# An MLP stage that takes its block products in two phases, up first and down second, with hidden blocks and their differences kept in DRAM

### Which function is being tuned?

```python
# every layer: x = x + MLP(RMSNorm(x)),  D_MODEL = 1024, D_FF = 4096
h = rmsnorm(x, g) @ w_up            # (1088, 4096): 1024 prompt + 64 sample tokens
h = jnp.maximum(h, 0) ** 2
x = x + h @ w_down                  # (1088, 1024)
```

### What does the change do?

`mlp_fourteen` takes the place of `mlp_seven`. A stage has two phases. A job is now a pair (s, m): s is a set, 0 to 31, and m one of the seven products.

*Up phase* (s = 1 to 15, set 0 plain as before). The seven products of a set accumulate in PSUM so that four hidden blocks come out: h11 (products 1, 2), h12 (6 and 3), h22 (5 and 7) and h21 (4). They run in the order 1, then product 4 of the set before, 2, 5, 6, 3, 7. A block is copied out by ACT (`first`), added to and passed through ReLU by DVE (`more`, `hidden`) and squared by ACT. Then DVE makes four differences t1 to t4 (`first_difference`, `next_differences`, `last_difference`). The seven results are the data operands of the later down products and are stored in a DRAM tensor, `hidden_rows`, 272 KB each.

*Down phase* (s = 16 to 31). Two hidden sets (512 rows) make one 2 x 2 block product again, also done in seven, for output tiles in two passes p = 0, 1. SP loads the operands of a pair from DRAM, 544 KB each, into the buffers that x and its sums have left; ACT makes their high (`operand_high`), DVE their low (`operand_low`), once for both passes. Each down product is two halves of 12 matmuls, each added to xT by DVE (`added`).

*Weights.* In both phases a set needs four sums or differences (s1 to s4) and seven highs and lows. s3 and s2 are written in place over the loaded blocks, and POOL makes a sum directly before the low that uses it. The blocks of two sets lie in `raw` and in a new buffer `rawn` with a piece of UH. The diagonal for the row scale moves from DVE (one op) to ACT (nine).

```diff
-    order, slot_of = "2543167", (0, 2, 1, 3)
+    order, slot_of = "1563724", (0, 2, 1, 3)
+    top = G - 1
+    for s in range(1, 2 * G):
+        sequence = "125637" if s < G else "1256374" if s == 2 * G - 1 else order
+        late = [(s - 1, "4")] if 1 < s <= G else []
+        jobs += [(s, "1")] + late + [(s, m) for m in sequence[1:]]
+    parked = {"1": "h11", "2": "h21", "3": "h22", "5": "t1", "6": "t2", "7": "h12", "4": "t4"}
...
+    for q in range(Q):
+        for y, m in enumerate(order):
+            turn_at.setdefault(at_job[(top, m)] + 3 if q == 0 else at_job[(G + 2 * q - 2, "1")] + 6 + y, []).append((q, m))
...
         @block_.sync
...
+            for s in range(1, top + 1):
+                if s == top:
+                    load_operand(0, "2")
+                store(s, "1")
+                if s == top:
+                    load_operand(0, "5")
+                need(pool_, ("low", (s, "4")))
+                load_weights(s + 2)
...
         @block_.tensor
...
+            def up(s, m):
+                need(pool_, ("low", (s, m)))
...
+                elif m in "637":
+                    need(act_, ("first", s, {"6": "h11", "3": "h22", "7": "h12"}[m]))
+                else:
+                    need(dve_, ("more", s, "h22"))
...
+            def downward(d, m):
+                q, p = d // 2, d % 2
+                need(pool_, ("low", (G + d, m)))
+                if p == 0:
+                    need(dve_, ("operand_low", q, m))
+                w = [slot((G + d, m), half).rearrange("p (k n) -> p k n", k=2) for half in (0, 1)]
+                for i in (0, 1):
+                    need(dve_, room(d, m, i))
...
         @block_.scalar
...
+            for j, (s, m) in enumerate(jobs):
+                if s < G and m in "156":
+                    first(s, m)
+                if j + 4 < len(jobs):
+                    high_of(jobs[j + 4])
+                if s < G and m in "3724":
+                    square(s, {"3": "h12", "7": "h22", "2": "h11", "4": "h21"}[m])
+                for q, mm in turns(j):
+                    operand_high(q, mm)
...
         @block_.gpsimd
...
+            for s, m in jobs:
+                if m == "5":
+                    s1(s)
+                if m == "6":
+                    s3(s)
+                    s2(s)
+                if m == "3":
+                    s4(s)
+                low_of((s, m))
...
         @block_.vector
...
+                else:
+                    added(d, m, 0)
+                    added(d, m, 1)
+                if m == "7" and s < G:
+                    first_difference(s)
+                if m == "1" and 1 < s <= G:
+                    next_differences(s - 1)
+                if (m == "2" and 1 < s < G) or (s, m) == (G, "5"):
+                    last_difference(s - 1)
+                for q, mm in turns(j - 1):
+                    operand_low(q, mm)
...
-                    mlp_seven(pr, I, layer, ps, W, wslots, rawd, xT, x, hidden, row[:], gcols[:, 1 + 2 * layer],
+                    mlp_fourteen(pr, I, layer, ps, W, wslots, rawn, hid, xT, x, hidden, row[:], gcols[:, 1 + 2 * layer],
```

More of the change, by code:

```diff
@@ new lines, in _ @@
+            for m in order:
+                load_operand(1, m)
+            for d in range(2 * Q):
+                q, p = d // 2, d % 2
+                again = p == 1 and q + 2 < Q
+                for m in "1563" if again else "":
+                    load_operand(q + 2, m)
+                if d + 2 < 2 * Q:
+                    need(pool_, ("low", (G + d, "4")))
+                    load_weights(G + d + 2)
+                for m in "724" if again else "":
+                    load_operand(q + 2, m)
@@ L2219, in _ @@
+                for y in range(8):
+                    sp.wait_ge(s_[f"stored{y}"], 32)
         @block_.tensor
@@ L2460, in _ @@
[L2460 to L2467 removed]
+            high_of(jobs[0])
@@ new lines, in operand_low, with lower @@
+            def operand_low(q, m):
+                hi, lo = pair(m, q % 2)
+                need(act_, ("operand_high", q, m))
+                step(("operand_low", q, m), V.tensor_tensor(r32(lo), lo, r32(hi), ALU.subtract))
+            def lower(n, t):
+                c = slice(hw * t, hw * t + hw)
+                need(act_, ("scaled", n, t))
+                y = down.index((n, t))
+                dve.wait_ge(s_[f"stored{y % 8}"], 16 * (y // 8 + 1))
+                step(("lower", n, t), V.scalar_tensor_tensor(out=r32(low[:, n, c]), in0=xT[:, n, c], scalar=gcols[:, n:n + 1], in1=r32(high[:, n, c]),
+                                                             op0=ALU.mult, op1=ALU.subtract))
@@ L2682, in _ @@
-            for y, (n, t) in enumerate(down):
-                add(G - 1, n, t)
-                if low is not None and y >= 1:
-                    lower(*down[y - 1])
-            if low is not None:
-                lower(*down[-1])
+                x_sum("7", k)
+            hidden(0, "h22", acc(2))
+            for m in "67":
+                for k in range(4):
+                    x_low(m, k)
+            next_differences(0)
+            need(pe_, ("plain", 1, 0))
+            hidden(0, "h21", acc(3))
@@ new lines, in _ @@
+            for k in range(4):
+                x_low("4", k)
+            last_difference(0)
+            waiting = []
+            for j, (s, m) in enumerate(jobs):
+                d = s - G
+                if m == "4" and s < G:
+                    need(pe_, ("M", s, "4"))
+                    parked_free("h21", s)
+                    need(dve_, ("t4", s - 1))
+                    hidden(s, "h21", acc(up_acc(s, "4")))
+                elif s < G:
+                    if m in "372":
+                        more(s, m)
+                else:
+                    added(d, m, 0)
[8 more added lines that the diff above has]
+                    operand_low(q, mm)
+                for n, t in waiting:
+                    lower(n, t)
+                waiting = closes.get((d, m), []) if low is not None else []
@@ L2690 @@
+            for n, t in down[14:]:
+                c = slice(hw * t, hw * t + hw)
+                need(act_, ("squared", n, t))
+                if n == 6:
+                    need(pool_, ("sum_up",) + down[9])
+                else:
+                    need(dve_, ("sum_up", 6, t))
+                step(("sum_up", n, t), V.tensor_tensor(total[:, c], total[:, c], squares(n)[:, c], ALU.add))
+                if waiting:
+                    lower(n, t)
 class Tiles:
```

693 lines of the change are left out of this document (290 added, 403 removed).

### What does the profiler show before the change?

The page is one execution under the profiler, slowest core; times in us unless marked ns, Lnnn a source line. Parts: engine busy times, 40 slices in busy tenths (PEclk is TensorE's granted clock), DMA queues, the critical chain, the costliest instruction groups (busy, mean ns, idle before and its releaser), DMA issues. The chain is left out here.

```text
span 3458.2 us, 54690 instructions
## 1 busy us (share of the span) xinstructions
PE 3249.8 (94%) x22572; PEld 3033.5 (88%) x22572; DVE 1632.3 (47%) x2715; ACT 1045.6 (30%) x1940; POOL 1291.6 (37%) x878
## 2 busy tenths in 40 slices
PE   7999988899999999999998898999889999999998
PEld 7999867889999999997887587788669999999998
DVE  5961157626544445541012254565564744455443
ACT  5310145324332232341001233233232422223334
POOL 4433224444644444454321121111124544444453
PEclk9999989999999999999999898999899999999999
DMA  4111323231111111123232322000231111111111
GB/s 146 43 38 56 102 26 73 47 104 44 43 50 43 38 50 50 50 70 130 78 102 72 89 44 59 9 6 8 93 137 42 45 44 37 50 50 50 50 38 71
DMA packets 257881, 205.13 MB, mean 59 GB/s; under 512 B 66053, under 2 KB 222207, under 8 KB 257220
## 3 DMA queue, kind: packets, MB, share of 16 engines
q1 hardware_dynamic: 252108, 201.21, 19.9%
q10 hardware_dynamic: 5528, 0.45, 0.1%
HBM read 159.42 MB, written 33.40 MB: 56 GB/s over the span
## 5 line engine op out<-in xcount | busy, mean ns | idle before, releaser
L2229 PE MATMUL ps<-u_r,wslots_r 128*128 128x272 f32 x5784 | 747.5, 289 | 9.3 <-DVE u_r L2565 3.0
L2229 PEld LDWEIGHTS ps<-u_r,wslots_r 128*128 128x128 f32 x5784 | 735.7, 189 | 14.7 <-DVE u_r L2565 6.1
L2229 PE MATMUL ps<-low_r,wslots_r 128*128 128x272 f32 x3312 | 579.3, 289 | 5.1 <-ACT low_r L2392 3.2
L2229 PEld LDWEIGHTS ps<-low_r,wslots_r 128*128 128x128 f32 x3312 | 479.2, 189 | 7.3 <-ACT low_r L2392 4.3
L2229 PE MATMUL ps<-hn_r,wslots_r 128*128 128x272 f32 x2472 | 476.3, 291 | 4.7 <-DVE hn_r L2565 3.0
L2575 DVE TENSOR_TENSOR xT<-xT,ps 128x544 f32<-128x544 f32 x480 | 338.4, 718 | 285.6 <-PE ps L2229 285.5
L2229 PEld LDWEIGHTS ps<-hn_r,wslots_r 128*128 128x128 f32 x2472 | 375.7, 190 | 8.1 <-DVE hn_r L2565 6.1
L2486 POOL TENSOR_TENSOR wslots<-rawm 128x512 f32<-128x512 f32 x150 | 197.6, 1318 | 379.4 <-PE ps L2229 367.6
L1777 PE MATMUL ps<-hn_r,wslots_r 128*128 128x364 f32 (+1 forms) x1392 | 274.6, 330 | 11.0 <-DVE Z L1990 4.9
L2491 POOL TENSOR_TENSOR wslots_r<-rawd,wslots_r 128x512 fp32r<-128x512 f32 x128 | 169.5, 1335 | 278.4 <-ACT wslots_r L2375 278.4
L1777 PEld LDWEIGHTS ps<-hn_r,wslots_r 128*128 128x128 f32 x1392 | 236.3, 189 | 17.5 <-DVE Z L1990 7.6
(11 more groups left out here) (705 smaller groups left out, 5662.2 us busy)
## 6 DMA issues: line engine op xcount, KB each, us to landing
rawm<-in_w_up SPq DMA_DIRECT2D x63, 512.0 KB, 4.7
rawd<-in_w_down SPq DMA_DIRECT2D x112, 256.0 KB, 2.8
raw<-in_w_in_even SPq DMA_DIRECT2D x28, 512.0 KB
xT<-x_saved SPq DMA_DIRECT2D x2, 4368.0 KB, 15.6
more_r<-more_r SPq DMA_DIRECT2D x28, 256.0 KB, 3.4
xT<-in_cache_fox_kv SPq DMA_DIRECT2D x12, 512.0 KB, 4.0
x_saved<-Z SPq DMA_DIRECT2D x1, 4368.0 KB, 14.8
Z<-in_x_prompt SPq DMA_DIRECT2D x8, 512.0 KB, 4.7
```

The lines of the kernel that those rows point to most:

```text
L2229: m = pe.matmul(acc(i)[:, c], r32(w), r32(moved[:, qw * c:qw * (c + 1)]), start=start, stop=stop, skip_group_check=True)
```

### How fast was the old version?

| | us |
|---|---|
| median of three runs | 3456.53 (3455.5 to 3459.98) |
| the profiled execution, span from first to last instruction | 3458.2 |
| MLP stage of layer 0 in it | 811.65 to 1570.67 |
| MLP stage of layer 1 in it | 2675.66 to 3434.79 |
| PE busy | 3249.8 (94%) |

### What happened to the run time?

Change in run time: -2.2%.

The kernel after takes **3380.75 us** (median of four runs, 3377.95 to 3384.26), the kernel before, timed beside it, 3458.26 (3455.5 to 3461.2): a ratio of 0.9775, with an interval of 0.9761 to 0.9789. That is 77.5 us less. The forecast was 3383, 73 less than the 3456.5 that it started from. The total is right.

The account below looks back on a forecast made before the run. PE was taken as the bound: matmul count times pace, plus holes. Per layer -48.0 - 20.6 + 7 + 5 + 9 + 9 + 2 = -36.6, two layers -73; 3458.2 - 73 = 3385, less 1.7 = 3383 us, range 3335 to 3435.

Parts of the forecast that it names:

- Fewer matmuls, -48.0 a layer: Down products: seven of 24 matmuls a set replace 192, so 384 fewer a layer at 0.1251 us, -48.0 us.
- The old holes go, -20.6: Both MLP stages: PE's 12.6 us of waits entering down tiles and 8.0 of single holes vanish, -20.6 us a layer.
- Up phase, +7: Steady up-phase sets: PE waits 0.5 us a set for ACT's copy of M5, 14 sets, +7 us a layer.
- four or five of DVE's ops fall between, 3.1: Up-phase chain to ACT's copy of M5: DVE's ops falling between POOL's sums and lows add 3.1 us.
- five ops of about 0.64: Up-phase chain: ACT's highs, squares and copy of M5 run from 12.1 to 15.3 us of the set.
- Down phase, +5: Down-phase pairs: POOL's work and DVE's operand lows make two products late, 0.7 us a pair, seven pairs, +5 us a layer.
- DRAM, 0: Stores of hidden blocks and loads of operands through DRAM are covered, costing 0.
- Start, +9: Start of each layer: PE waits for ACT's late copies of M1 and M5, 8 us plus 1 for clock, +9 us.
- Change of phase, +9: Between up and down phase: DVE's queue before operand_low 5 costs 5.5 us, later products and clock more, +9 us a layer.
- Tail, +2: End of each layer: ACT's six squares and six scalings, 7.8 us with 3.0 under PE, +2 us.
- all is covered: Whole stage: ACT and DVE find gaps, only start, phase change and tail cost, 10 us a layer; 3340 us, chance 24%.
- a pace set by the weight chain: Up and down sets: nothing on POOL overlaps ACT or DVE, 2.1 us lost a set; 3485 us, chance 6%.

Follow-up runs that it names:

- e9_more: Kernel after, with product 1 made twice in each of the 16 down-phase sets, 384 matmuls a layer more: 3461.84 us.
- e7_pool1: Kernel after, with POOL making the fourth sum of each up-phase set twice: 3396.83 us.
- e8_pool2: Kernel after, with POOL making the fourth sum of each up-phase set three times: 3435.12 us.
- e12_dve: Kernel after, with DVE making the lows of operands 1, 5, 6 and 3 twice in five of eight down-phase pairs: 3436.31 us.
- e10_store: Kernel after, with every hidden block and difference stored to DRAM twice: 3378.61 us.
- e2_phase: Kernel after, with DVE making the first pair's operand lows ahead of the last differences at the change of phase: 3373.51 us.
- e1_start: Kernel after, with DVE making set 0's last hidden block right after the third, ahead of the x lows: 3380.19 us.
- e3_tail: Kernel after, with six of POOL's 12 additions of squares moved ahead of its last low: 3381.27 us.
- e6_tail2: Kernel after, with four of POOL's 12 additions of squares put in its idle time directly ahead of its last low: 3375.55 us.
- e4_lower: Kernel after, with DVE's scaled lows at layer 0's end made one a product's turn, the rest at the end: 3375.17 us.
- e11_best: Kernel after, with e2_phase, e5_start2 plus product (1,3)'s block earlier, one scaled low a turn, and additions of squares split between DVE and POOL: 3364.3 us.
- e5_start2: e1_start, with DVE also making set 1's second product's block before the lows of operands 7 and 4: 3373.73 us.

### Why was the prediction right, and where it was not?

By its own steps:

1. *Fewer matmuls, -48.0 a layer.* Right. e9_more gives 384 matmuls back and costs 38.0 us in layer 0's stage and 46.0 in layer 1's; the difference to 48 goes with shorter holes and, in layer 0, the clock.
2. *The old holes go, -20.6.* Right in kind; in layer 1 they were 22.8 us, since its tail was 2.1 us shorter with the stage as long.
3. *Up phase, +7.* **Wrong: 0.** The chain was the right one, e7_pool1 and e8_pool2 make PE wait for exactly that copy; its length was mis-sized by 2.0 us of 15.3. 1.5 of them is the step "four or five of DVE's ops fall between, 3.1", which held each op for a full delay: three of them cost POOL 1.2 us together, and two, which end in its waits for ACT, nothing. 0.4 is the step "five ops of about 0.64", which start 0.52 to 0.55 apart.
4. *Down phase, +5.* **Wrong: 0**, a pair has 1.2 us to spare (e12_dve) where I had it 0.7 over. An operand_low took 1.69 us in the mean, inside my bounds of 1.34 and 3.27.
5. *DRAM, 0.* Right, by e10_store.
6. *Start, +9.* Right in its sum and in the copy of M1, but not in its parts: one hole of 6.1 and 2.7 of clock, where I had 4.3 for M1's copy, 3.8 for M5's and 1 for the clock. That the two sums agree is in part luck. A wait for M5's copy is not seen in this trace; it is 0.91 to 1.00 us in e2_phase, e9_more and e10_store, and e1_start showed that the second late copy comes out, with 8.31 us, once the first is gone.
7. *Change of phase, +9.* Right: 5.2 + 0.8 + 0.2 and some 2.7 of clock, where I had 5.5, 2.4 and 1.
8. *Tail, +2.* **Wrong: +7.1 and +6.4.** The step is the count of the work behind the last product: ACT's six squares and scalings, without POOL's additions. e3_tail and e6_tail2, where the end moves with them, show that these are the end.
9. *Not foreseen:* the hole in the last set of layer 0, 3.1 us and its clock, from DVE's scaled lows, which e4_lower takes away.

For layer 0: -48.0 - 20.6 + 8.8 + 8.9 + 7.1 + some 5.8 = -38.0, measured -36.4; layer 1: -48.0 - 22.8 + 8.8 + 8.7 + 6.4 = -46.9, measured -46.7. Terms 3 and 4 were 12 us a layer too dear, 24 in all, and 8 and 9 were 4 to 11 us too cheap, 15 in all. That they cancel so far is luck, and it leaves 10 us: the stages are 83.1 us shorter, where the sum had 73. The total came out within 3 us of the forecast because the rest of the program was 2.3 us longer in the trace, and because the medians lie 77.5 us apart where the two traced executions lie 80.8. Of the signs that the prediction named, the lengths of a set (21.08) and of a pair (42.2), both holes, DVE's longer ops and POOL's load (530 us of 723 in layer 0) came; the wait for ACT's copy in every set did not. The lesson is less the total than the margins: of the rivals, "all is covered" had the steady sets right but not the ends, and a pace set by the weight chain was 0.9 us of POOL's work a set away (1.29 added, 0.35 lost), less than one of its instructions.

### What carries over to other kernels?

These are lessons of one kernel. Where PE's row is gapless, count its matmuls first: here they were the whole gain, to 0.2%. Then price the ends of the phases by what stands in each engine's queue ahead of the one result that PE wants, and look at every engine there, not only those that the change touches; here the steady sets forgave more than a walk of the chain said, the ends less. An engine's idle share is not its room: DVE was idle 28% of a pair and had room for 1.2 us of 42, and taking away one late result uncovers the next one.

### What did the runs show of the hardware?

- DVE's ops with both inputs in SBUF and POOL's slow each other: ops of DVE that take 0.72 us alone took 1.4 to 1.8 us beside POOL, while POOL's own went from 1.29 to 1.6 and 1.8. The sum of both engines' work overstates the loss: in one set's chain POOL's ops grew by 1.2 us where 3.1 had been counted, as two of DVE's five ops end in POOL's waits and the other three cost it 0.33 to 0.48 us each.
- ACT's small ops start 0.52 to 0.55 us apart although each is recorded as 0.61 to 0.65: in a chain of five that is 0.4 us.
- The granted clock around a hole, as the mean of 20 us of which 8 lie before its end: with holes of 6 to 8.3 us it was 0.83 in every kernel here. With those of 5.2 us at the change of phase it was 0.83 in the kernel after but 0.91 in both layers of e1_start, one of e6_tail2 and one of e10_store. With shorter ones: 1.00 and 0.91 with 2.86 (e2_phase, layers 0 and 1), 1.00 twice with 2.85 and 0.91 twice with 4.7 (e11_best), 1.00 and 0.91 with 2.21 (e9_more), and in e5_start2 1.00 in layer 0 and 0.83 in layer 1 with 3.3. So one length of hole did not give one clock, and which comes stays open here. In e5_start2 it goes with the gain of layer 0 only.
